# An encoder layer on 8 cores: the rows of the first eight loads 3328 bytes apart in DRAM instead of 3076

## The chip, the cores and the metric

The kernel runs on all 8 cores of one Trainium2 chip, each core with its own program data and no communication between cores. The metric is the time in microseconds (us) of one execution on the slowest core. Cores 0 to 3 are one die, cores 4 to 7 the other.

## The reference

One encoder layer is applied with the same weights to two requests, `x_prompt` and `x_sample`, each of 512 tokens by 1024 columns, all float32. Cut to what is computed:

```python
h = rms_norm(x, norm_attn_g)
proj = h @ w_in                      # 1024 x 2304
qa, ka, va = first 512, next 128, next 128 columns      # 8 query heads on 2 key/value heads of 64
ya = softmax(rope(norm(qa)) @ rope(norm(ka)).T / 8) @ va            # over all 512 tokens
qb, kb, vb = next 3 x 512 columns                       # 8 heads of 64
yb = softmax(qb @ kb.T / 8 + bias, over an 8 x 16 window of the 8 x 64 grid) @ vb
y = concat(rms_norm(ya, g_a), rms_norm(yb, g_b))
x = x + y @ w_out
x = x + square(relu(rms_norm(x, norm_mlp_g) @ w_up)) @ w_down       # 1024 -> 4096 -> 1024
return rms_norm(x, final_norm_g)
```

## The kernel before, in words

**Who does what.** Four cores share a request. A core owns 128 of its 512 tokens (16 grid columns of 8 rows) and computes their output rows. It needs the keys and values of group A for all 512 tokens of the request, so it computes those itself for all 512. Its tokens come in an order of its own: first the 128 that it owns, then the neighbours of its window, then the rest.

**Products in three passes.** Every float32 matrix operand is split in two reduced-precision parts, high and low, and each product is high x high plus high x low plus low x high. So each loaded piece passes three engines: ScalarE makes the high part (`hi`, line 855), VectorE the low part as the difference (`lo`, line 1064; three pieces on GpSimd, line 1375), and TensorE multiplies.

**Pieces.** Everything that TensorE multiplies by comes in 96 pieces, numbered in the order of use, and the SyncE queue (SP) loads them in this order with one transfer each (`load_piece`, issued from line 491). Each piece goes to a slot of a ring in SBUF: 13 slots `w_raw`, later 8 slots `late_raw` and 6 slots `early_raw`. `SLOT` and `AFTER`, computed ahead by `place_pieces`, say which slot a piece takes and how many pieces must have been used up before its transfer may be issued. The first 13 pieces wait for nothing.

**The first eight pieces** (numbers 0 to 7, `IN_KV`) are the ones that the change is about. They come from one DRAM tensor, `xkv`, which the host writes in `x_rows_layout`. It has 1024 rows, one for each column of the model. A row holds 512 token values (the transposed tokens of this core), 256 weights (the key/value columns of `w_in` for this model column) and one gain of the first norm: 769 float32 values, 3076 bytes. A piece is 128 rows, one for each SBUF partition.

**The first stage.** SP issues the eight `xkv` transfers, then the four query pieces of `w_in` (`IN_QA`, 512 KB each, in rows of 2 KB), then the query/key pieces of group B (`IN_QK`, rows of 4 KB), with a table in between. For each of the eight pieces ScalarE waits until it has landed, multiplies the tokens by the gain into `x_hi` (line 869), splits the 256 weights (line 855), and from the second piece on squares the tokens of the piece before (`x_sq`, line 863). VectorE makes `x_lo` (line 1078) and the low weights, and adds up squares (line 1074). TensorE does the key/value products (line 556). Then ScalarE waits for the first query piece and splits it (line 855, shape 128x1024), and VectorE takes turns between splits and additions of squares. When all squares are added, TensorE sums them over the partitions (line 595), ScalarE takes the root (`x_rms`, line 877), and the attention stages follow, then the output product and the two MLP products in four chunks.

**Order.** The order on every engine is written out by hand, and each step waits on counting semaphores: `w_landed` for a piece in its slot, `hi_split` and `lo_dve` for its two halves, `w_used` for a piece that TensorE is done with. SP itself waits for `x_ms_ready` (set behind line 595) before it issues the window bias (line 508), and for `w_used` before it reuses a slot.

Of the kernel before, what the change touches and what calls it, by code (L numbers as in the profile page):

```python
# [26 lines left out]
P = 128  # L27
D = 1024
# [23 lines left out]
QA_COLS = AH * HD  # L52
A_COLS = QA_COLS + 2 * KVH * HD
# [2 lines left out]
KV = 2 * KVH * HD  # L56
CHUNKS = FF // D
X_ROW = SEQ + KV + 1
IN_KV = 0
IN_QA = IN_KV + DT  # L60
QA_PIECES = DT // 2
# [81 lines left out]
def yT_block(g, j):  # L143

    return 4 * (1 - g) + j
# [43 lines left out]

def x_rows_layout(tokens, w_in, gain):  # L190

    return np.concatenate([tokens.T, w_in[:, QA_COLS:A_COLS], gain[:, None]], 1)


def bias_layout(q, table):
# [13 lines left out]
def encoder_program(nc, xkv_in, x_in, w_in, bias_c, final_gain, w_out, w_up, w_down, tables_c,  # L209
                    ident_c, y_out):  # L210
    with ExitStack() as ctx:
# [188 lines left out]
        def piece(n):  # L400

            if n < IN_QA:
                return xkv_in[n * P:(n + 1) * P, :]
            if n < IN_QK:
                k = 2 * (n - IN_QA)
                return w_in[k * P:(k + 2) * P, 0:QA_COLS].rearrange("(k p) c -> p k c", p=P)
            if n < IN_V:
                k = n - IN_QK
                return w_in[k * P:(k + 1) * P, A_COLS:A_COLS + QK_COLS]
            if n < OUT:  # L410
                k = 2 * (n - IN_V)
                return w_in[k * P:(k + 2) * P, A_COLS + QK_COLS:].rearrange("(k p) c -> p k c", p=P)
            if n < UP[0]:
                k = yT_block((n - OUT) // 4, (n - OUT) % 4)
                return w_out[k * P:(k + 1) * P, :]
            for c in range(CHUNKS):
                if UP[c] <= n < UP[c] + DT:
                    k = n - UP[c]
                    return w_up[k * P:(k + 1) * P, c * D:(c + 1) * D]
                if DOWN[c] <= n < DOWN[c] + DT:  # L420
                    k = c * DT + n - DOWN[c]
                    return w_down[k * P:(k + 1) * P, :]
# [26 lines left out]
        def raw(n):  # L449
            return held(n, w_raw, late_raw, early_raw)  # L450

        def x_raw(k):
            return w_raw[:, SLOT[IN_KV + k], 0:SEQ]

        def x_gain(k):
            return w_raw[:, SLOT[IN_KV + k], SEQ + KV:X_ROW]

# [6 lines left out]
        def landed(n):  # L464

            return w_landed[SLOT[n]], 16 * landings(n)
# [13 lines left out]
        def _(sp):  # L480
            def load_piece(n):
                if AFTER[n]:

                    sp.wait_ge(w_used, AFTER[n])
                if n >= RAW_SLOTS and SLOT[n] < DT and landings(n) == 2:

                    sp.wait_ge(x_sq_ready, SLOT[n] + 1)
                dst, src = w_raw[:, SLOT[n], 0:X_ROW] if n < IN_QA else raw(n), piece(n)
                if len(src.shape) == 3:
                    dst = dst.rearrange("p (k c) -> p k c", k=src.shape[1])  # L490
                sp.dma_start(dst, src).then_inc(landed(n)[0], 16)  # L491

            for n in range(IN_KV, IN_QA):
                load_piece(n)
# [38 lines left out]
        def _(pe):  # L533
# [26 lines left out]
            for k in range(DT):  # L560
                n = IN_KV + k

# [285 lines left out]
        def _(act):  # L848
# [18 lines left out]
            for k in range(DT):  # L867
                act.wait_ge(*landed(IN_KV + k))
                nc.scalar.mul(x_hi[:, k, :], x_raw(k), x_gain(k)).then_inc(x_hi_ready, 1)  # L869
# [563 lines left out]
```

## Time and profile before

| | us |
|---|---|
| median of 3 runs | 196.0 |
| lowest and highest of the 3 | 194.82 and 217.12 |
| the profiled execution, its own time | 196.24 |
| its span, first to last instruction, slowest core (core 0) | 194.5 |
| spans of the 8 cores | 193.1 to 194.5 |

The span is what the trace shows. The time of the same execution is 1.74 us longer, which is what lies around the span. Over the span of core 0 TensorE's matmuls are busy 94%, VectorE 79%, ScalarE 75% and the 16 DMA engines take 52.38 MB through the SP queue, busy 84.7%.

The page cuts the span into 40 slices of 4.86 us. The rows for the DMA, in tenths of busy time and in GB/s, begin with these eight slices (39 us): 5 9 9 9 9 9 9 9 and 134 265 314 251 324 333 282 339. TensorE's row begins with 7 6 7 9 6 8 9 9. The clock granted to TensorE is full throughout.

### The profile page before, as it was taken

To read this page: it belongs to the slowest core of one execution; us is meant where nothing else is said; L and a number is where in the kernel's file an instruction comes from. 1 tells how busy PE (TensorE), PEld (TensorE's weight loads), DVE (VectorE), ACT (ScalarE), POOL (GpSimd) and SP (SyncE) were. 2 spreads that over 40 slices of the span, in tenths; PEclk is the share of its full clock that TensorE was granted. 3 is DMA by queue.
4 is the path that set the end of the run, shared out by engine and by line. 5 is a ranking of instruction groups with operands and counts; after the bars stand their busy time and mean duration, and the time that the engine had idled before them with its cause. 6 is when DMAs were issued, how large, how long until landed. Compare 5 with 4: busy or idle time off the path is not lost.

```text
span 194.5 us, 2737 instructions; the slowest of 8 cores (193.1 to 194.5 us)
## 1 busy us (share of the span) xinstructions
PE 181.9 (94%) x980; PEld 150.7 (78%) x980; DVE 152.8 (79%) x208; ACT 146.6 (75%) x231; POOL 12.3 (6%) x13
## 2 busy tenths in 40 slices
PE   7679689999999999999999999999999999999980
PEld 7679358778868788988687888888888888888880
DVE  0469694699793989718999999999969999599521
ACT  3778564987829896989369999998789777996112
POOL 0000001400000000067000000000000000000130
PEclk9999999999999999999999999999999999999997
DMA  5999999999999999307999999999999999991003
GB/s 134 265 314 251 324 333 282 339 284 312 332 342 301 297 305 410 143 0 175 309 270 336 340 292 334 321 349 329 295 322 322 372 319 320 325 350 53 0 3 108
DMA packets 16158, 52.56 MB, mean 270 GB/s; under 512 B 1680, under 2 KB 2064, under 8 KB 16144
## 3 DMA queue, kind: packets, MB, share of 16 engines
q1 hardware_dynamic: 16144, 52.38, 84.7%
q8 instruction: 8, 0.13, 0.3%
q14 instruction: 6, 0.05, 0.1%
HBM read 51.85 MB, written 0.52 MB: 269 GB/s over the span
## 4 chain that ended last, share of the span: by engine, by line
PE 69%; DVE 9%; DMA 8%; ACT 7%; issue 3%; SPq 2%; ACTq 0%; DVEq 0%
PE ps L536 18%; PE ps L538 17%; PE ps L537 17%; DMA w_raw<-w_in 8%; DVE w_lo L1064 5%; PE ps L576 5%; PE ps L662 3%; PE ps L580 3%; ACT w_hi L855 2%; SPq L491 2%; PE ps L792 2%; PE ps L637 2%; DVE x_sq L1074 1%; ACT probs L933 1%; PE ps L605 1%
## 5 line engine op out<-in xcount | busy, mean ns | idle before, releaser
L1064 DVE TENSOR_TENSOR w_lo<-w_raw,w_hi 128x1024 fp32r<-128x1024 f32 (+1 forms) x63 | 70.1, 1145 | 7.5 <-ACT w_hi L855 6.8
L855 ACT CAST w_hi<-w_raw 128x1024 fp32r<-128x1024 f32 (+1 forms) x66 | 62.2, 980 | 9.3 <-DMA w_raw<-w_in 5.6
L1064 DVE TENSOR_TENSOR late_lo<-late_raw,w_hi 128x1024 fp32r<-128x1024 f32 x24 | 28.0, 1222 | 4.3 <-ACT w_hi L855 4.2
L536 PE MATMUL ps<-w_hi,uT_hi 128*128 128x512 f32 (+1 forms) x72 | 26.7, 371 | 0.0
L538 PE MATMUL ps<-w_hi,uT_lo 128*128 128x512 f32 (+1 forms) x72 | 26.4, 367 | 0.0
L855 ACT CAST w_hi<-late_raw 128x1024 fp32r<-128x1024 f32 x24 | 24.2, 1056 | 2.4 <-PE ps L538 2.4
L536 PE MATMUL ps<-w_hi,x1T_hi 128*128 128x512 f32 x64 | 25.4, 397 | 0.0
L538 PE MATMUL ps<-w_hi,x1T_lo 128*128 128x512 f32 x64 | 25.0, 390 | 0.0
L537 PE MATMUL ps<-w_lo,x1T_hi 128*128 128x512 f32 x42 | 16.4, 390 | 0.0
L537 PE MATMUL ps<-late_lo,uT_hi 128*128 128x512 f32 (+1 forms) x44 | 15.9, 362 | 0.0
L538 PEld LDWEIGHTS ps<-w_hi,uT_lo 128*128 128x128 f32 x72 | 13.5, 188 | 2.4
L536 PEld LDWEIGHTS ps<-w_hi,uT_hi 128*128 128x128 f32 x72 | 13.5, 188 | 2.3
L536 PEld LDWEIGHTS ps<-w_hi,x1T_hi 128*128 128x128 f32 x64 | 12.0, 188 | 2.9 <-DVE w_lo L1064 0.3
L538 PEld LDWEIGHTS ps<-w_hi,x1T_lo 128*128 128x128 f32 x64 | 12.0, 188 | 2.6
L1078 DVE SCALAR_TENSOR_TENSOR x_lo<-w_raw,x_hi 128x512 fp32r<-128x512 f32 x8 | 6.0, 751 | 9.4 <-ACT x_hi L869 9.4
L580 PE MATMUL ps<-w_lo,x_hi 128*128 128x512 f32 x32 | 10.4, 406 | 1.4 <-DVE w_lo L1064 1.2
L576 PE MATMUL ps<-w_hi,x_hi 128*128 128x512 f32 x32 | 10.2, 401 | 1.2 <-ACT w_hi L855 1.1
L537 PE MATMUL ps<-w_lo,uT_hi 128*128 128x512 f32 (+1 forms) x28 | 10.5, 374 | 0.0
L1375 POOL TENSOR_TENSOR w_lo<-w_raw,w_hi 128x1024 fp32r<-128x1024 f32 x3 | 7.1, 2406 | 47.9 <-ACT w_hi L855 47.9
L576 PE MATMUL ps<-w_hi,x_lo 128*128 128x512 f32 x32 | 9.9, 392 | 0.0
L869 ACT ACTIVATE x_hi<-w_raw 128x512 fp32r<-128x512 f32 x8 | 5.7, 718 | 5.1 <-DMA w_raw<-xkv 5.1
L580 PEld LDWEIGHTS ps<-w_lo,x_hi 128*128 128x128 f32 x32 | 5.9, 188 | 4.4 <-DVE w_lo L1064 3.3
(147 smaller groups left out, 334.0 us busy)
## 6 DMA issues: line engine op xcount, KB each, us to landing
w_raw<-w_up SPq DMA_DIRECT2D x21, 512.0 KB, 16.2
late_raw<-w_down SPq DMA_DIRECT2D x19, 512.0 KB, 14.7
w_raw<-w_in SPq DMA_DIRECT2D x16, 512.0 KB, 16.9
w_raw<-w_down SPq DMA_DIRECT2D x13, 512.0 KB, 17.5
w_raw<-w_out SPq DMA_DIRECT2D x8, 512.0 KB, 17.8
w_raw<-xkv SPq DMA_DIRECT2D x8, 384.5 KB, 9.6
early_raw<-w_up SPq DMA_DIRECT2D x6, 512.0 KB, 12.8
late_raw<-w_up SPq DMA_DIRECT2D x5, 512.0 KB, 10.7
```

What stands on the lines that cost most here:

```text
L491: sp.dma_start(dst, src).then_inc(landed(n)[0], 16)
L536: nc.tensor.matmul(out, a_hi, b_hi, start=first, stop=False, skip_group_check=shared)
L537: nc.tensor.matmul(out, a_hi, b_lo, start=False, stop=False, skip_group_check=shared)
L538: return nc.tensor.matmul(out, a_lo, b_hi, start=False, stop=last, skip_group_check=shared)
L576: nc.tensor.matmul(ps[bank][:, :], x[:, k, tok(t)], hi(n)[:, c0:c0 + BANK], start=first and x is x_hi, stop=False)
L580: mm = nc.tensor.matmul(ps[bank][:, :], x_hi[:, k, tok(t)], lo(n)[:, c0:c0 + BANK], start=False, stop=last)
L662: mm = nc.tensor.matmul(ps[Y_BANKS[GRP_A]][:, h * HD:(h + 1) * HD], turned[:, b % T_SLOTS, tok(t)], pj_kv[:, v0:v0 + HD], start=(t == 0), ...
L855: nc.scalar.copy(hi(n), raw(n)).then_inc(hi_split, 1)
L869: nc.scalar.mul(x_hi[:, k, :], x_raw(k), x_gain(k)).then_inc(x_hi_ready, 1)
L1064: nc.vector.tensor_tensor(lo(n), raw(n), hi(n).bitcast(F32), ALU.subtract).then_inc(lo_dve, 1)
L1078: nc.vector.scalar_tensor_tensor(x_lo[:, k, :], x_raw(k), x_gain(k), x_hi[:, k, :].bitcast(F32), ALU.mult, ALU.subtract).then_inc(x_lo_rea ...
L1375: nc.gpsimd.tensor_tensor(lo(n), raw(n), hi(n).bitcast(F32), ALU.subtract).then_inc(lo_pool, 1)
```

## The change

The host writes each row of `xkv` into a row of 832 float32 values, 3328 bytes; the last 63 values are zeros and are never read. The eight transfers name columns 0 to 769 of it. What lands in SBUF, the number of transfers, their order and their waits stay as they are.

```diff
 X_ROW = SEQ + KV + 1
+X_PITCH = 832
...
 def x_rows_layout(tokens, w_in, gain):
 
-    return np.concatenate([tokens.T, w_in[:, QA_COLS:A_COLS], gain[:, None]], 1)
+    rows = np.zeros((D, X_PITCH), np.float32)
+    rows[:, :X_ROW] = np.concatenate([tokens.T, w_in[:, QA_COLS:A_COLS], gain[:, None]], 1)
+    return rows
...
             if n < IN_QA:
-                return xkv_in[n * P:(n + 1) * P, :]
+                return xkv_in[n * P:(n + 1) * P, 0:X_ROW]
```

## Rows read from the trace of the kernel before

**Rows 1.** The chain that ended last, core 0, first 36 us: start, us, what.

```profile
5.36 14.80 DMA w_raw<-w_in
20.18 1.05 ACT w_hi L855
21.26 1.23 DVE w_lo L1064
...
31.64 0.80 PE ps L595 x8
```

**Rows 2.** ScalarE in order of time, core 0: start, us, instruction, [idle before].

```profile
4.87 0.72 ACT L869 ACTIVATE x_hi<-w_raw 128x512 fp32r<-128x512 f32 x1 [2.63 <-DMA w_raw<-xkv]
11.48 0.72 ACT L869 ACTIVATE x_hi<-w_raw 128x512 fp32r<-128x512 f32 x1 [1.11 <-DMA w_raw<-xkv]
18.17 0.63 ACT L863 ACTIVATE x_sq<-w_raw 128x512 f32<-128x512 f32 x1
20.18 1.04 ACT L855 CAST w_hi<-w_raw 128x1024 fp32r<-128x1024 f32 x1 [1.38 <-DMA w_raw<-w_in]
32.46 0.26 ACT L877 ACTIVATE x_rms<-ps,eps 128x4 f32<-128x4 f32 x1 [2.54 <-PE ps L595]
```

**Rows 3.** ScalarE in order of time, core 6, from 20 us.

```profile
20.02 1.04 ACT L855 CAST w_hi<-w_raw 128x1024 fp32r<-128x1024 f32 x1 [1.14 <-DMA w_raw<-w_in]
32.26 0.26 ACT L877 ACTIVATE x_rms<-ps,eps 128x4 f32<-128x4 f32 x1 [2.78 <-PE ps L595]
```

**Rows 4.** ScalarE in order of time, core 7, from 16 us.

```profile
16.01 0.73 ACT L869 ACTIVATE x_hi<-w_raw 128x512 fp32r<-128x512 f32 x1 [0.31 <-DMA w_raw<-xkv]
18.91 1.03 ACT L855 CAST w_hi<-w_raw 128x1024 fp32r<-128x1024 f32 x1
31.15 0.27 ACT L877 ACTIVATE x_rms<-ps,eps 128x4 f32<-128x4 f32 x1 [3.33 <-PE ps L595]
```

**Rows 5.** Spans of the cores and granted TensorE clock.

```profile
core 0: 194.5 us, clock 0.995
...
core 6: 194.1 us, clock 0.995
core 7: 193.2 us, clock 0.990
```

**Rows 6.** DMA of core 0 from 2 to 12 us: packets and rate, then busy share.

```profile
DMA packets 985, 2.68 MB, mean 268 GB/s; under 512 B 104, under 2 KB 104, under 8 KB 985
...
q1 hardware_dynamic: 985, 2.68, 94.9%
```

**Rows 7.** The same from 4 to 8 us.

```profile
DMA packets 327, 0.90 MB, mean 226 GB/s; under 512 B 33, under 2 KB 33, under 8 KB 327
...
q1 hardware_dynamic: 327, 0.90, 96.5%
```

**Rows 8.** The same from 8 to 12 us.

```profile
DMA packets 476, 1.27 MB, mean 317 GB/s; under 512 B 55, under 2 KB 55, under 8 KB 476
...
q1 hardware_dynamic: 476, 1.27, 95.7%
```

**Rows 9.** The same from 14 to 18 us.

```profile
DMA packets 498, 1.04 MB, mean 260 GB/s; under 512 B 34, under 2 KB 34, under 8 KB 498
...
q1 hardware_dynamic: 498, 1.04, 101.7%
```

**Rows 10.** The same from 110 to 130 us.

```profile
DMA packets 1760, 6.42 MB, mean 321 GB/s; under 512 B 194, under 2 KB 194, under 8 KB 1760
...
q1 hardware_dynamic: 1760, 6.42, 100.9%
```

**Rows 11.** SP queue, line 491, first 40 us: ns min/median/max of an issue.

```profile
L491 SPq DMA_DIRECT2D w_raw<-xkv x8: 372/438/982, 0.7 to 4.3; - x8
L491 SPq DMA_DIRECT2D w_raw<-w_out x3: 575/578/1117, 38.4 to 39.6; - x3
```

**Rows 12.** SP queue in order of time, core 0: start, us, issues.

```profile
64.05 1.68 SPq L491 DMA_DIRECT2D early_raw<-w_up  x3
```

## The prediction

> **What bounds the kernel now.** I read the chain of waits first, for the stage in which the changed transfers lie. On the slowest core it starts in the SP queue, sits 14.80 us in a DMA, the first query piece of `w_in`, and goes on with that piece's split on ScalarE at 20.18 us and VectorE's half of it; it ends its first stage with TensorE's sum of squares at 31.64 us [rows 1]. The reader is to see that the `xkv` transfers are not named in it, but stand in the same queue ahead of the transfer that is. What makes that piece late is what has to pass before it.
>
> Next I read ScalarE in order of time, which tells where a landing was waited for. On core 0 the first `xkv` piece is waited for until 4.87 us and the fourth until 11.48 us. From there ScalarE runs without a gap to 18.80 us (18.17 plus 0.63), and then waits 1.38 us for the query piece [rows 2]. Core 6 waits 1.14 us at the same place [rows 3]. Core 7 does not wait there: its last wait for an `xkv` piece ends at 16.01 us, and the split starts at 18.91 us when ScalarE is free [rows 4]. So the start of this one split is set by the DMA on some cores, by ScalarE's own row of work on others, and that row in turn hangs on the landing of a middle `xkv` piece.
>
> Third, how much a shift there is worth. From that split to the root of the sum of squares (line 877) it is 12.28 us on core 0 (20.18 to 32.46), 12.24 on core 6 (20.02 to 32.26) and 12.24 on core 7 (18.91 to 31.15) [rows 2 to 4]. From the root to the end it is 162.0 us on core 0 (194.5 less 32.46), 161.8 on core 6 and 162.05 on core 7 [rows 5]. Three cores that enter 1.3 us apart leave 1.3 us apart. Nothing in the remaining 174 us takes up a shift or adds to it. A microsecond won or lost at this split is a microsecond of the kernel, and what differs between the cores now is nothing but the landings of the first 20 us.
>
> **The cost of an `xkv` row in the DMA.** In a stretch the busy share times 16 engines times its length, divided by the packets that are not semaphore increments (those under 512 B: over the whole trace there are 1680 of them, 16 for each of 105 transfers), is the mean time of a data packet. From 2 to 12 us only `xkv` rows move: 0.949 x 160 us / (985 - 104) = 172 ns [rows 6]. It is not even: 0.965 x 64 / (327 - 33) = 210 ns from 4 to 8 us [rows 7], but 0.957 x 64 / (476 - 55) = 145.5 ns from 8 to 12 us [rows 8]. The packets carry 2.68 MB / 881 = 3.04 KB each, one row.
>
> The neighbours for comparison are rows that start on multiples of 1 KB. From 14 to 18 us mostly the 2 KB rows of the query pieces move: 1.017 x 64 / 464 = 140 ns at 2.24 KB [rows 9]. From 110 to 130 us only 4 KB rows: 1.009 x 320 / 1566 = 206 ns at 4.10 KB [rows 10]. A straight line between the two gives 170 ns for 3076 bytes.
>
> **The change, part by part.**
>
> Removed: that 3076-byte rows start wherever the one before ended, so at every multiple of 4 bytes; afterwards each starts on a multiple of 256. An engine moves 8 x 128 / 16 = 64 of these rows, and all of them stand ahead of the first query piece. What one row saves counts 64 times there. The price of a ragged start is not shown by itself, so I bound it. The line above gives 172 - 170 = 2.4 ns, or 0.15 us for 64 rows. At the lower end it is zero: the 145.5 ns of 8 to 12 us are for the same ragged rows, and lie below the line. At the upper end the whole excess of 172 over 145.5 ns goes, 26.5 x 64 = 1.7 us. In the other direction, all rows could go as the 4 to 8 us stretch does now: (210 - 172) x 64 = 2.4 us lost. I take 0.15 us, since the line uses the mean of the whole stretch against aligned rows, while the two ends each take one half of the stretch for the whole; they stay for the range.
>
> What of it is on the path: on core 0 the split waits for the DMA, so 0.15 us comes off in full, and up to 1.38 us would without anything else being earlier. On cores such as core 7 it comes off as far as the middle pieces land earlier, about half to all of it; they have 1.3 us in hand against core 0 [rows 5]. So the slowest core gains 0.15 us.
>
> Here a rule of the Trainium skill can be held against the rows: *DMA: Bandwidth & Descriptors*, section "How a descriptor splits into AXI transactions". It says that a read which starts off a 256 B boundary begins with a transaction from the boundary below, whose unused bytes still cost beats of 32 B. By it a ragged 3076-byte row costs 97 to 104 beats, 100.5 on the mean, and an aligned one 97, so 3.5%, which by estimate would be 0.4 us for 64 rows of 172 ns instead of 0.15. The rows do not show such a share: 8 to 12 us is faster than the line for aligned rows.
>
> Added: 252 bytes between rows that no packet touches. The bytes moved stay 3.15 MB; the tensor's extent grows by 8%. I cost it at nothing, below at nothing, above at the 2.4 us named. The source is now strided rather than one run. What that costs to issue is shown: whole-row pieces of `w_out` take 578 ns each to issue [rows 11], pieces of `w_up`, whose rows lie 16 KB apart, 1.68 / 3 = 0.56 us [rows 12]. Nothing. The eight issues take 438 ns at the median [rows 11], against some 1.4 us in which an `xkv` piece passes the DMA (384.5 KB at 268 GB/s), so even half as much again would stay hidden behind the transfers.
>
> Moved: nothing. No instruction, wait, transfer or queue place changes on any engine; TensorE, VectorE and ScalarE do the same work at the same clock.
>
> **The sum.** The profiled execution took 196.24 us, 194.5 of span and 1.74 around it. Less 0.15 us that is 196.1 us. The median of the three runs is 0.24 us lower than the profiled one, so on its scale I expect 195.8 us.
>
> **Rivals.**
>
> *The slow start is the ragged rows' doing.* The rate of 226 GB/s from 4 to 8 us against 317 GB/s after it would come from the row starts, and go with them: 145.5 ns per row, 1.7 us off the query piece's landing. On core 0 that is more than the 1.38 us wait, but the middle pieces come earlier too, so nearly all of it is kept: 194.3 us. For it speaks that the chain lies in this DMA. Against it, that the same rows go at 145.5 ns right after, and that all eight cores begin to load in these microseconds, which is reason enough for a slow start. The skill's rule above is the milder form of this rival. Chance 0.14.
>
> *The new spacing meets itself in the memory.* Each engine works through rows a fixed distance apart, and 8 rows are 26,624 bytes instead of 24,608. If the rounder distance brings the 16 engines, or the cores that share a memory, onto the same part of it together, rows take what they take in the worst stretch now. The place is the wait of ScalarE for the middle `xkv` pieces and the query piece, the price 38 ns x 64 = 2.4 us: 198.4 us. It is a loss from any figure above 172 ns per row, and one of over 2% from 172 + 61 = 233 ns, since 2% of 196 is 3.9 us or 61 ns x 64. Against it: rows of 4 KB at far rounder distances run at 321 GB/s [rows 10]. Chance 0.09.
>
> *The change does not reach the DMA.* The packets are the same in number and size, and if a packet's time is set by the side that writes SBUF, or by the sharing among cores, the start address in DRAM is of no account. Then it is 196.0 us, up to the scatter of runs. Chance 0.12; it is hard to tell from my forecast by the time alone.
>
> **How the numbers follow.** The forecast, 195.8 us, has a chance of 0.65; together with the third rival 0.77 for no visible change. Runs of the kernel scatter by about a microsecond downward (194.82 against 196.0), so the range for these two alone is 194.9 to 196.8. To hold eight in ten it reaches to the first rival's 194.3 and part of the way to the second's: 194.2 to 197.4 us. Two per cent, 3.9 us, is about what a measurement of this kernel tells from no change. A gain of that size needs 111 ns per row, below the best stretch in the trace, and ScalarE's row of work would have to move as much; a loss of that size needs 233 ns, above the worst. So faster by over 2% 0.03, within 2% 0.94, slower by over 2% 0.03.
>
> **What would show it.** In the profile of the changed kernel the first query split should start at 18.9 to 20.2 us on all cores, the root 12.2 us behind it and the end 162 us behind that. The mean data packet from 2 to 12 us should come out at 165 to 175 ns and the slow stretch from 4 to 8 us should still be there. If that stretch is gone and the split starts near 18.4 us on core 0, the first rival holds; if packets take 200 ns and ScalarE waits for each of the eight pieces, the second. The prediction is wrong if the 162 us behind the root change, as nothing in it was touched.

## The result and the profile after

Over 15 runs each, the median went from 195.26 us (lowest 194.7) to 194.34 us (lowest 193.83). The ratio is 0.995, with a 95% interval of 0.9937 to 0.9962: 0.92 us faster, nearly four times the half-width of that interval (0.24 us), and well within 2%. Ratios in this document leave out executions on a die with a lowered clock (such as the 217.12 and 216.3 us here) and those over 1.5% above the fastest of their kernel, and starts 128 and distance 4096 below have no ratio, as cores 0 to 3 of their chip were granted a clock of about 0.91 in every execution.

The profiled execution of the changed kernel took 193.83 us, the lowest of its 15, and that of before 196.24 us, above all of its 15 but the 217.12. The two traces therefore differ by 2.4 us, more than the change is worth. I read from them where the time went, and its size from the repeated runs.

The spans and clocks of the cores, against [rows 5]:

```profile
core 0: 192.0 us, clock 0.994
...
core 6: 191.6 us, clock 0.992
core 7: 191.9 us, clock 0.996
```

The eight cores now lie between 191.6 and 192.0 us; before it was 193.1 to 194.5. The clock is the same. Next, the chain of waits of the slowest core (core 4) in the first 36 us, which answers to [rows 1]: start, us, what.

```profile
2.11 8.07 DMA w_raw<-xkv
10.20 0.72 ACT x_hi L872
...
16.98 0.53 ACT x_sq L866
17.52 1.06 ACT w_hi L858
18.60 1.22 DVE w_lo L1067
...
28.93 0.80 PE ps L598 x8
```

(The edit adds three lines to the file, so line 855 is now 858, 869 is 872, 877 is 880.) The first query piece of `w_in` is gone from the chain. In its place stand one of the `xkv` transfers, until 10.20 us, and then ScalarE's own row of work up to the query split at 17.52 us. ScalarE in order of time on the same core, against [rows 2]:

```profile
10.20 0.72 ACT L872 ACTIVATE x_hi<-w_raw 128x512 fp32r<-128x512 f32 x1 [0.48 <-DMA w_raw<-xkv]
16.89 0.63 ACT L866 ACTIVATE x_sq<-w_raw 128x512 f32<-128x512 f32 x1
17.52 1.05 ACT L858 CAST w_hi<-w_raw 128x1024 fp32r<-128x1024 f32 x1
29.76 0.26 ACT L880 ACTIVATE x_rms<-ps,eps 128x4 f32<-128x4 f32 x1 [3.11 <-PE ps L598]
```

On core 4 the split starts as soon as ScalarE is free; cores 1 and 7 still wait for the query piece, 0.37 and 0.64 us. On the eight cores it starts at 17.28 to 17.71 us, against 18.89 to 20.18 before; from there to the root it is 12.24 us as before (17.52 to 29.76), and from the root to the end 162.2 us (192.0 less 29.76). So all of the gain lies ahead of this split, in these two traces.

The DMA on core 4, from 2 to 12, 4 to 8 and 8 to 12 us, against [rows 6 to 8]:

```profile
DMA packets 945, 2.60 MB, mean 260 GB/s; under 512 B 100, under 2 KB 100, under 8 KB 945
q1 hardware_dynamic: 945, 2.60, 97.1%
```

```profile
DMA packets 321, 0.88 MB, mean 219 GB/s; under 512 B 36, under 2 KB 36, under 8 KB 321
q1 hardware_dynamic: 321, 0.88, 97.3%
```

```profile
DMA packets 430, 1.18 MB, mean 294 GB/s; under 512 B 48, under 2 KB 48, under 8 KB 430
q1 hardware_dynamic: 430, 1.18, 100.6%
```

With the arithmetic of the prediction, a row takes 184 ns on the mean from 2 to 12 us, 218 ns from 4 to 8 and 168 ns from 8 to 12. On core 0 before it was 172, 210 and 145.5 ns. But the cores of one trace differ by as much: from 2 to 12 us it was 172 to 186 ns on the eight cores before (mean 178) and is 177 to 184 after (mean 181). Over all 1024 rows of a core, mean of eight cores, it went the other way, from 182 to 177 ns, and 5 ns on each of an engine's 64 rows are 0.3 us. **The mean row hardly changed, and yet the pieces land more than a microsecond earlier.** The issues of the DMA with their median time to landing show the latter: the first line is core 0 before, the second core 0 after.

```profile
w_raw<-xkv SPq DMA_DIRECT2D x8, 384.5 KB, 9.6
```

```profile
w_raw<-xkv SPq DMA_DIRECT2D x8, 384.5 KB, 8.2
```

On the eight cores it was 8.9 to 10.1 us before and is 7.9 to 8.6 after. How both can be true is told by the landing events. Each of the 16 DMA engines reports its share of a transfer, and the transfer has landed when the last one has. Counted from the first `xkv` packet, mean of the eight cores, the first engine reported its share of the eighth piece at 10.1 us before and at 10.9 after; the last engine at 15.4 us before and at 13.5 after. The distance between them, the **spread**, went from 5.3 to 2.6 us. The fast engines lost a little, the slow ones won much, and only the slow ones are waited for.

### The profile page after: what moved, and what is told of

The parts are those of the page before. It is cut to its first block, busy times and chain, and to the rows that moved or that the text cites. A ratio compares the mean times of both kernels' runs of the same rounds, so it can differ in the third digit from the quotient of the medians.

```text
span 192.0 us, 2737 instructions; the slowest of 8 cores (191.6 to 192.0 us)
## 1 busy us (share of the span) xinstructions
PE 181.6 (95%) x980; PEld 150.7 (78%) x980; DVE 153.1 (80%) x208; ACT 146.7 (76%) x231; POOL 11.4 (6%) x13
## 4 chain that ended last, share of the span: by engine, by line
PE 70%; ACT 11%; DVE 9%; DMA 4%; issue 3%; SPq 1%; ACTq 0%; DVEq 0%
PE ps L539 18%; PE ps L541 18%; PE ps L540 18%; DVE w_lo L1067 5%; PE ps L579 5%; DMA w_raw<-xkv 4%; ACT w_hi L858 3%; PE ps L665 3%; PE ps L583 3%; PE ps L795 2%; ACT x_hi L872 2%; PE ps L640 2%; DVE x_sq L1077 1%; ACT x_sq L866 1%; ACT probs L936 1%
## 5 line engine op out<-in xcount | busy, mean ns | idle before, releaser
L541 PEld LDWEIGHTS ps<-w_hi,uT_lo 128*128 128x128 f32 x72 | 13.5, 188 | 2.3
L539 PEld LDWEIGHTS ps<-w_hi,uT_hi 128*128 128x128 f32 x72 | 13.5, 188 | 2.3
L579 PE MATMUL ps<-w_hi,x_hi 128*128 128x512 f32 x32 | 10.1, 398 | 0.1
L540 PEld LDWEIGHTS ps<-late_lo,uT_hi 128*128 128x128 f32 x44 | 8.3, 188 | 1.4
## 6 DMA issues: line engine op xcount, KB each, us to landing
w_raw<-w_in SPq DMA_DIRECT2D x16, 512.0 KB, 15.4
early_raw<-w_up SPq DMA_DIRECT2D x6, 512.0 KB, 13.7
```

Of the source, the lines that this page charges most:

```text
L539: nc.tensor.matmul(out, a_hi, b_hi, start=first, stop=False, skip_group_check=shared)
L540: nc.tensor.matmul(out, a_hi, b_lo, start=False, stop=False, skip_group_check=shared)
L541: return nc.tensor.matmul(out, a_lo, b_hi, start=False, stop=last, skip_group_check=shared)
L579: nc.tensor.matmul(ps[bank][:, :], x[:, k, tok(t)], hi(n)[:, c0:c0 + BANK], start=first and x is x_hi, stop=False)
```

## The experiments

Three theories went in. *Start*: aligned row starts are what counts. *Spacing*: the distance between rows counts. *Placement*: the tensor is 8% larger, and what lies behind it has moved. The later runs refine the second. Beside the ratio I give the pass, which is the time from the first start to the last end of an `xkv` packet, and the spread of the eighth piece, both from the packets and landing events of the profiled execution, mean of eight cores. For the kernel before they are 15.1 and 5.3 us, for the change 13.1 and 2.6. Each is one execution.

### Ragged starts at the new distance

```diff
-X_PITCH = 832
+X_PITCH = 833
```

> Rows 3332 bytes apart: nearly the distance of the change, but ragged starts again (every multiple of 4 bytes). Start theory (the gain of 0.9 us comes from aligned row starts): the gain is lost, ratio 0.999 to 1.001 to the kernel before, first query split at 18.9 to 20.2 us as before. Spacing theory (the gain comes from rows lying further apart, so that engines meet less in the memory): gain kept, ratio 0.994 to 0.996, split near 17.5 us. Placement theory (the tensor is 8% larger and what lies behind it has moved): gain kept too.

Ratio 0.9978 (0.9965 to 0.9992): 194.82 against 195.23 us. Pass 13.7 us, spread 4.1 us. On six of the eight cores the query split waits for its DMA, by 0.54 to 1.37 us; on core 0:

```profile
18.38 1.05 ACT L858 CAST w_hi<-w_raw 128x1024 fp32r<-128x1024 f32 x1 [0.77 <-DMA w_raw<-w_in]
```

None of the three theories named this. Somewhat less than half of the gain is kept.

### Only the size of the tensor

```diff
-    return np.concatenate([tokens.T, w_in[:, QA_COLS:A_COLS], gain[:, None]], 1)
+    rows = np.zeros((D + 84, X_ROW), np.float32)
+    rows[:D] = np.concatenate([tokens.T, w_in[:, QA_COLS:A_COLS], gain[:, None]], 1)
+    return rows
```

> Rows 3076 bytes apart as before; 84 rows that nothing reads are added at the end of the tensor, so it has the size of the changed one (3.41 MB). Placement theory: ratio 0.994 to 0.996 as for the change. Start theory and spacing theory: 0.999 to 1.001, split at 18.9 to 20.2 us.

Ratio 0.9999 (0.9984 to 1.0013), as start and spacing would have it; placement falls. Its profiled execution took 194.77 us, so it shows the old distance in a quicker execution than the trace of before: pass 14.0 us, spread 4.3 us, and on core 7

```profile
18.81 1.05 ACT L857 CAST w_hi<-w_raw 128x1024 fp32r<-128x1024 f32 x1 [0.63 <-DMA w_raw<-w_in]
```

This is a better yardstick for the change than the trace of before, whose pass at the same distance is 1.1 us longer. Against it the pass of the change is 0.9 us shorter, about the measured gain, though its mean row over the 1024 is slower, 177 ns against 171. The agreement is that of one execution with another: the trace at 3332 bytes has a pass 0.3 us shorter than this one and took 0.3 us longer.

### The start alone: 4, 252 and 128 bytes past the boundary

```diff
 X_PITCH = 832
+X_OFF = 1
...
-    rows[:, :X_ROW] = np.concatenate([tokens.T, w_in[:, QA_COLS:A_COLS], gain[:, None]], 1)
+    rows[:, X_OFF:X_OFF + X_ROW] = np.concatenate([tokens.T, w_in[:, QA_COLS:A_COLS], gain[:, None]], 1)
...
-                return xkv_in[n * P:(n + 1) * P, 0:X_ROW]
+                return xkv_in[n * P:(n + 1) * P, X_OFF:X_OFF + X_ROW]
```

(`X_OFF` is 63 for 252 bytes and 32 for 128.)

> Rows 3328 bytes apart, each starting 4 bytes past a multiple of 256 and so all alike. If any start off a 32 or 64 byte boundary costs (start theory, strict form): gain lost, ratio 0.999 to 1.001. If the cost is by bytes fetched from the boundary below (the Trainium skill, DMA: Bandwidth & Descriptors, section on how a descriptor splits into AXI transactions: 97 beats here as for the aligned row, by estimate no cost): gain kept, 0.994 to 0.996. Spacing theory: gain kept.

Ratio 0.9949 (0.9933 to 0.9965), pass 13.0 us, spread 2.6 us.

> Rows 3328 bytes apart, each starting 252 bytes past a multiple of 256. Fetching from the boundary below (same section of the Trainium skill) would make each row 104 beats against 97, by estimate 7% of 64 rows of 177 ns, 0.8 us later than the change: ratio about 0.999. Strict start theory: 0.999 to 1.001 as well, with e3 the same as e4. Spacing theory and placement theory: gain kept, 0.994 to 0.996.

Ratio 0.9944 (0.9927 to 0.9961), pass 13.1 us, spread 2.8 us. The split on core 7:

```profile
17.36 1.05 ACT L859 CAST w_hi<-w_raw 128x1024 fp32r<-128x1024 f32 x1 [0.15 <-DMA w_raw<-w_in]
```

> Rows 3328 bytes apart, each starting 128 bytes past a multiple of 256. Starts 4 and 252 kept the gain; a theory that only the middle of a block costs gives 0.999 to 1.001 here. Distance theory: 0.994 to 0.996, eight pieces through the DMA in 13.0 us.

204.31 us (204.01 to 204.88, 8 runs) against 205.09 us (204.55 to 205.8, 11 runs): 0.8 us less, without an interval. The clock of cores 0 to 3 was 0.909 on the mean here and 0.918 for the kernel before, so this difference alone shows little. The stage of the change can be read all the same: pass 13.2 us, spread 2.7 us, and the split starts at 17.2 to 18.0 us, against 18.0 to 18.8 in the run with the longer tensor, on another chip.

With that the start theory is dead for a constant start: at 0, 4, 128 and 252 bytes past a multiple of 256 the gain is there, if all rows begin at the same place. So is the size that one would work out from the Trainium skill's rule on transactions (*DMA: Bandwidth & Descriptors*, "How a descriptor splits into AXI transactions"): start 252 should have cost 0.8 us by estimate, and cost nothing within 0.3 us.

### The distance alone

```diff
-X_PITCH = 832
+X_PITCH = 1024
```

(1024 values are 4096 bytes; the runs after it have 800, 864 and 961 values, 3200, 3456 and 3844 bytes.)

> Rows 4096 bytes apart, aligned. Distance theory (a multiple of 256 is enough): 0.994 to 0.996. A theory by which the 16 engines must be kept off the same part of the memory: 8 rows are now 32768 bytes, all engines at the same phase of 32 KB, so the gain goes or turns into a loss, 0.999 to 1.01.

204.38 us (204.19 to 205.09, 11 runs) against the same 205.09 us: 0.7 us less, on the same chip and with the same reservation. Pass 12.9 us, spread 1.6 us, the most even of the first six; the split starts at 17.2 to 18.4 us. The rounder distance that I had feared shows no harm.

> Rows 3200 bytes apart, 124 bytes between them; starts and distance are multiples of 128, not of 256. If any distance that is a multiple of 64 or 128 serves: ratio 0.994 to 0.996. If it must be a multiple of 256: 0.998 to 1.001, the eight pieces through the DMA in 13.7 to 14 us and not 13.0. If it is the size of the gap between rows: between the two, near 0.998.

Ratio 0.9927 (0.9903 to 0.995), pass 13.2 us, spread 1.8 us. A gap of 124 bytes gives all of the gain, so neither a multiple of 256 nor a large gap is needed. The DMA is not out of the way everywhere: cores 1, 3, 5 and 7 wait 0.38 to 0.60 us at the split, and core 0 does not:

```profile
17.66 1.04 ACT L858 CAST w_hi<-w_raw 128x1024 fp32r<-128x1024 f32 x1
```

> Rows 3456 bytes apart, 380 bytes between them, again a multiple of 128 and not of 256. Gap theory: 0.994 to 0.996, at least the gain of 3328. Multiple of 256: 0.998 to 1.001. Multiple of 128: 0.994 to 0.996, but then e7 as well.

Ratio 0.9944 (0.9919 to 0.9969), pass 12.9 us, spread 1.5 us: the multiple of 128, as the run before.

> Rows 3844 bytes apart, 768 bytes between them, ragged starts. Gap theory: 0.994 to 0.996. Multiple of 256 or of 128 needed: as 3332 bytes, 0.997 to 0.999, or nothing.

Ratio 1.0002 (0.997 to 1.0033). That is too kind: by its rule the ratio leaves out three executions of 198.14 to 198.27 us, at a granted clock of 0.983 and above on every core. Over all eleven at 0.98 and above the median is 196.85 us, against 196.04 for the kernel before, and they scatter from 194.89 to 198.27. Pass 13.9 us, nearly as for 3332, but spread 2.8 us. By the time alone it is a plain miss for the gap theory. The cores tell more. Core 2 of the profiled execution ends 1.8 and 2.7 us behind its neighbours:

```profile
core 1: 192.7 us, clock 0.997
core 2: 194.5 us, clock 0.992
core 3: 191.8 us, clock 0.994
```

and in its ScalarE row there is a wait that the prediction had not on its list, for the last value piece of `w_in`:

```profile
51.85 1.05 ACT L858 CAST w_hi<-w_raw 128x1024 fp32r<-128x1024 f32 x1 [2.16 <-DMA w_raw<-w_in]
```

Since a run counts its slowest core, one such wait on one of eight cores is enough. It is not the only late one: core 6, with 194.3 us, does not wait there and falls behind between 154 and 163 us, by four waits for pieces of about 1 us each. Whether the distance of the first rows brings such waits about was not tried. The median over all cores of the timed runs is hardly moved by them, so I set it beside the ratio:

| distance, start | chip | median span of a core | before, same chip | less |
|---|---|---|---|---|
| 3076, longer tensor | first | 192.70 | 192.80 | 0.10 |
| 3332, ragged | first | 192.45 | 192.80 | 0.35 |
| 3328, start 4 | first | 192.00 | 192.80 | 0.80 |
| 3328, start 252 | first | 192.00 | 192.80 | 0.80 |
| 3200 | second | 192.50 | 193.50 | 1.00 |
| 3456 | second | 192.25 | 193.50 | 1.25 |
| 3844, ragged | second | 192.70 | 193.50 | 0.80 |

By this measure the ragged distances gain, but less than the even ones on the same chip: 0.35 against 0.80, and 0.80 against 1.00 and 1.25. The pass sorts them the same way, 12.9 to 13.2 us for these multiples of 128, 13.7 and 13.9 us for the ragged ones, 14.0 and 15.1 us at 3076, but by little: the last run of this document, again at 3328 bytes, has a pass of 13.6.

### The rows alone

Two kernels without the layer, each core loading 24 transfers to a stretch (8 pieces, three times over), the stretches in one order and in the opposite one.

> Leaves the layer out: each core only loads rows of 3076 bytes into SBUF, 24 transfers of 128 rows to a stretch, SP waiting for all between stretches, and stores its tokens. Stretches in order by distance and start: 3076; 3328; 3332; 3136; 3200; 4096; 3328 with start 128; 3076; 3328. Distance theory (what counts is a distance that is a multiple of 256, whatever the start): the stretches of 3328, 4096 and 3328 with start 128 take some 29 us, those of 3076 about 2 us more, 3332, 3136 and 3200 between. Start theory (ragged starts cost by their offset): 3328 with start 128 slow as 3076, 3332 too. If the effect lives only in the first 15 us of the program (a cold memory): all stretches but the first the same within 0.3 us.

> The same stretches in the opposite order: 3328; 3076; 3328 with start 128; 4096; 3200; 3136; 3332; 3328; 3076. Distance and start theory: each layout takes the time that it took in the other order. Cold memory: the first stretch, now 3328, is the slow one, by the same amount.

The SP queue of core 0 in order of time, first, second, eighth and ninth stretch; a stretch lasts until the next begins. `rows_a` is 3076 bytes, `rows_b` 3328.

```profile
4.69 19.92 SPq L46 DMA_DIRECT2D held<-rows_a  x24
38.98 18.51 SPq L46 DMA_DIRECT2D held<-rows_b  x24
72.64 18.59 SPq L46 DMA_DIRECT2D held<-rows_c  x24
...
239.78 18.52 SPq L46 DMA_DIRECT2D held<-rows_a  x24
272.67 15.93 SPq L46 DMA_DIRECT2D held<-rows_b  x24
304.24 0.35 SPq L49 DMA_DIRECT2D y_out<-y  x1
```

```profile
3.95 18.75 SPq L46 DMA_DIRECT2D held<-rows_b  x24
37.69 17.68 SPq L46 DMA_DIRECT2D held<-rows_a  x24
70.10 17.07 SPq L46 DMA_DIRECT2D held<-rows_d  x24
...
228.59 14.86 SPq L46 DMA_DIRECT2D held<-rows_b  x24
259.24 15.14 SPq L46 DMA_DIRECT2D held<-rows_a  x24
290.58 0.35 SPq L49 DMA_DIRECT2D y_out<-y  x1
```

Mean of the eight cores: as the first stretch, 3076 takes 34.4 us and 3328 takes 33.5; as the second, 33.6 and 33.5; in the last two places, 32.2 and 31.9. Whatever the layout, the place in the program counts more (34 us at the start, 32 at the end) than the distance. The two orders mirror each other, so that the mean over both rids a layout of its place: 33.1 us for 3076, 32.7 for 3328, 32.5 for 3200, and 32.8 for each of 3136, 3332, 4096 and 3328 with start 128. The forecast of 2 us for the distance theory is missed by far. The difference of 0.9 us between the two as first stretch has the size of the kernel's gain, but it proves little: the eighth stretch shows it too (32.7 against 31.8), the ninth the reverse (31.7 against 31.9), and there is one execution of each order. What makes the early stretches slower was not tried. That memory has not been read before is not enough: the first seven stretches of the second order each read a tensor for the first time, and go from 33.5 to 31.9 us. The cores drift apart meanwhile (the last stretch begins between 259 and 270 us there), so that all start together remains possible and is not shown.

### A try at the next bound

Since ScalarE and VectorE now set the start, I moved VectorE's additions of squares to the idle GpSimd, in the changed kernel.

```diff
-            split(IN_QA)
-            add_squares(6, 7, (x_sq_ready, DT))
-            add_squares(0, 2, (x_sq_sum, 2))
...
+                nc.gpsimd.tensor_tensor(x_sq[:, a, :], x_sq[:, a, :], x_sq[:, b, :], ALU.add).then_inc(x_sq_sum, 1)
...
+            add_squares(0, 1, (x_sq_ready, 2))
```

(The seven calls now stand in the GpSimd block; two of those taken out and one of those put in are shown.)

> The change, and the seven additions of squares moved from VectorE to GpSimd, which is idle there. In the profile of the change VectorE works without a gap from the first query split to the low part of the fourth query piece, four additions of 0.6 us among its work. If VectorE's row sets the 12.24 us from split to root: the fourth low part ends when its high part does and one split later, 1.3 us earlier, and the root and the end with it: ratio about 0.988. If the DMA sets it, whose pieces ScalarE waits for there: no more than 0.3 us, ratio 0.993 to 0.995. If GpSimd's additions slow VectorE's own work: a part of the 1.3 us goes.

Ratio 1.0036 (1.0018 to 1.0053), so by estimate about 1.7 us behind the change (1.0036 against its 0.995; the change itself was not run on this chip), where 1.3 us ahead was possible. Pass 13.6 us, spread 2.8 us. VectorE by groups from 12 to 22 us (count, busy us, mean ns), in this kernel (core 7) and then in the change (core 4):

```profile
L1075 DVE SCALAR_TENSOR_TENSOR x_lo<-w_raw,x_hi 128x512 fp32r<-128x512 f32 x5 | 6.8, 1363 | 1.3 <-ACT x_hi L872 1.3
L1067 DVE TENSOR_TENSOR w_lo<-w_raw,w_hi 128x256 fp32r<-128x256 f32 x5 | 5.3, 1064 | 0.0
```

```profile
L1081 DVE SCALAR_TENSOR_TENSOR x_lo<-w_raw,x_hi 128x512 fp32r<-128x512 f32 x4 | 3.0, 749 | 0.4 <-ACT x_hi L872 0.4
```

The mean of `x_lo` is 1363 ns instead of 749. That GpSimd is the cause can be read within this one trace, from VectorE and GpSimd on core 7:

```profile
12.97 0.75 DVE L1075 SCALAR_TENSOR_TENSOR x_lo<-w_raw,x_hi 128x512 fp32r<-128x512 f32 x1 [0.40 <-ACT x_hi L872]
17.12 1.77 DVE L1075 SCALAR_TENSOR_TENSOR x_lo<-w_raw,x_hi 128x512 fp32r<-128x512 f32 x1
13.84 9.30 POOL L1356 TENSOR_TENSOR x_sq<-x_sq 128x512 f32<-128x512 f32 x6 [2.16 <-ACT x_sq L866]
```

On the eight cores the 32 `x_lo` that no addition overlaps take 750 to 753 ns. The split starts at 17.49 to 18.26 us, up to half a microsecond later than in the change, and split to root is 14.0 to 14.8 us instead of 12.24. Of the three outcomes written down it is the third, and more of it than I had allowed for: the slowing takes all of the 1.3 us and another 1.8 to 2.5. Which bound VectorE's row would have met without it stays open.

## Why the prediction was right, and where it was not

**The result.** 194.34 us lies in the range of 194.2 to 197.4, near its lower end; within 2% had a chance of 0.94, and it is within 2%. The direction was right. The forecast was 195.8, and half of the 1.5 us between has nothing to do with the change: the 196.0 us that it started from was the median of three runs, and over 15 it is 195.26. The other half is the step that failed, a term of the sum: what the change takes off, taken as 0.15 us for ragged starts, measured 0.92.

**Where the time is set** held. The chain led through the first query split, and in the traces the whole gain is found ahead of it. Split to root stayed at 12.24 us.

**That nothing behind it adds to a shift** held on the cores of the traces of before and after: root to end is 161.9 to 162.3 us on all sixteen. It is not a law. Core 2 at 3844 bytes had 164.05 us, with 2.16 us of waiting for a value piece. Cores 1 and 4 of the kernel before wait at the same place, 0.63 and 0.38 us, core 0 of the change 0.65, core 1 at 3332 bytes 1.53. There is a second point at which the DMA is only just in time, some 50 us in, and at 3844 bytes a third near 160 us.

**The cost of a row as a mean over the DMA engines** is what failed. I divided busy time by packets, compared 172 ns with a line through aligned rows, and called the difference of 2.4 ns the price. The eight cores of that same trace lie between 172 and 186 ns, so 2.4 ns from one of them says nothing. And the mean is the wrong measure: from 2 to 12 us it is 181 ns after, 178 before, and the pieces landed more than a microsecond earlier. A landing waits for the last of 16 engines, and a mean over them does not see how far they lie apart. The forecast of 165 to 175 ns is missed (177 to 184), and so is that of the split between 18.9 and 20.2 us, which came out at 17.3 to 17.7.

**The first rival** gave 194.3 us, which is the measured number, by a mechanism that did not occur. It wanted the slow stretch from 4 to 8 us gone and rows at 145.5 ns; the stretch is still there at 218 ns. Its gain of 1.7 us is nearly twice the measured one, and its time is right only because the median of before came down by 0.7 us as well. That is an accident.

**The second rival**, rows meeting each other at a rounder distance, is refuted by the gain, and 4096 bytes, where I would have feared it most, shows no loss either (pass 12.9 us). **The third**, that the DMA does not notice, is refuted by the interval of the ratio.

**What is shown and what is not.** Shown by times: a constant start of 4 or 252 bytes does not matter (128 by pass and split alone), the size of the tensor does not, and the distance does. Shown by times against 3332 bytes, and by the median over cores against 3844: multiples of 128 bytes do better than the two ragged distances. What goes with the gain is how far apart the DMA engines finish, but that this is the whole cause is not shown: at 3844 bytes the spread is 2.8 us, as small as with start 252, and the pass is 0.8 us longer, with a mean row of 187.5 ns over the 1024. Whether a multiple of 64 bytes would do was not tried in the kernel. Not shown either: why. No run here tells what the row distance does inside the memory, nor why rows that all begin at the same odd place fare better than rows that begin at different ones.

## What to carry to other kernels

Where a transfer is waited for at the start of a program, ask when its last DMA engine is done, not what the mean packet costs; the two cores shown above moved 268 and 260 GB/s from 2 to 12 us, and in the trace with the lower rate the eighth piece landed 1.9 us earlier, mean of eight cores. Try a row distance in DRAM that is a multiple of 128 bytes when the layout is yours to choose: it costs no instruction, and was worth 0.5% here, at 3200, 3328 and 3456 bytes. And before a gain is read off two profiled executions, look where each stands among the timed runs: these two differed by 2.4 us, of which 0.92 was the change.

## What the runs showed of the hardware that I had not expected

- Rows that begin 4, 128 or 252 bytes past a multiple of 256 load as fast as aligned ones if they all do (pass 13.0 to 13.2 us against 13.1).
- The engines' spread over one transfer, 5.3 us in the trace of before and 4.3 us in a quicker execution at the same distance, was 1.5 us at 3456 bytes, with the same total of bytes.
- The same 24 transfers take 34 us at the start of a program and 32 us at its end, with nothing but such transfers running on the eight cores.
- GpSimd additions on 128x512 float32 lengthen a VectorE operation of that size beside them from 0.75 to 1.77 us.
